# Two reciprocal roots moved from GpSimd to ScalarE, and the order of the last stores

**Profile.** The page is one execution under the profiler, slowest core; times in us unless marked ns, Lnnn a source line. Parts: engine busy times, 40 slices in busy tenths (PEclk is TensorE's granted clock), DMA queues, the critical chain, the costliest instruction groups (busy, mean ns, idle before and its releaser), DMA issues.

```text
span 408.4 us, 6574 instructions; the slowest of 8 cores (406.3 to 408.4 us)
## 1 busy us (share of the span) xinstructions
PE 392.9 (96%) x2322; PEld 342.0 (84%) x2322; DVE 270.2 (66%) x560; ACT 264.7 (65%) x448; POOL 176.4 (43%) x147
## 2 busy tenths in 40 slices
PE   5999999999999999999999999999999999999993
PEld 5999988788799989988787888888888888888882
DVE  2827989788899999877466777677767323232324
ACT  3667878879987875389364777777777433443334
POOL 4596365567788888300002423322233242224224
PEclk9699999899999999999999999999999999999998
DMA  7963694434445411346733476656666665666532
GB/s 195 322 214 138 183 305 172 172 139 142 167 138 190 154 57 51 124 135 216 249 125 126 133 273 181 194 179 191 198 184 181 201 201 168 203 202 203 159 104 104
DMA packets 20186, 71.17 MB, mean 174 GB/s; under 512 B 2249, under 2 KB 2458, under 8 KB 20154
## 3 DMA queue, kind: packets, MB, share of 16 engines
q1 hardware_dynamic: 20154, 70.75, 54.2%
HBM read 69.69 MB, written 1.05 MB: 173 GB/s over the span
## 4 chain that ended last, share of the span: by engine, by line
PE 74%; DVE 11%; ACT 7%; DMA 3%; issue 3%; POOL 1%; SPq 0%; POOLq 0%; ACTq 0%; DVEq 0%
PE acc L112 16%; PE acc L113 15%; PE acc L114 15%; PE acc L1891 14%; PE acc L1893 7%; DVE w_lo L1050 2%; ACT w_hi L681 2%; DMA first_raw<-first 2%; DMA w_raw<-w_units 1%; PE acc L1875 1%; PE acc L1799 1%; PE acc L1798 1%; ACT xn_hi L726 1%; DVE wk_lo L1265 1%; DVE acc L1038 1%
## 5 line engine op out<-in xcount | busy, mean ns | idle before, releaser
L681 ACT ACTIVATE w_hi<-w_raw 128x1024 fp32r<-128x1024 f32 x94 | 99.2, 1058 | 60.4 <-PE acc L114 53.4
L528 POOL TENSOR_TENSOR w_lo<-w_raw,w_hi 128x1024 fp32r<-128x1024 f32 x29 | 71.7, 2473 | 130.3 <-ACT w_hi L681 130.3
L1050 DVE TENSOR_TENSOR w_lo<-w_raw,w_hi 128x1024 fp32r<-128x1024 f32 x65 | 81.5, 1261 | 69.8 <-ACT w_hi L681 68.9
L1891 PE MATMUL acc<-hT,w_hi 128*128 128x512 f32 x240 | 84.8, 399 | 0.0
L1893 PE MATMUL acc<-hT,w_lo 128*128 128x256 f32 x240 | 67.4, 281 | 0.0
L1891 PEld LDWEIGHTS acc<-hT,w_hi 128*128 128x128 f32 x240 | 45.1, 188 | 11.3
L1038 DVE SCALAR_TENSOR_TENSOR acc<-u_sb,const_cols,acc 128x256 f32<-128x256 f32 x116 | 50.7, 482 | 0.0
L113 PE MATMUL acc<-w_lo,ff_hi 128*128 128x512 f32 x128 | 49.8, 389 | 0.0
L112 PE MATMUL acc<-w_hi,ff_hi 128*128 128x512 f32 x128 | 49.8, 389 | 0.0
L114 PE MATMUL acc<-w_hi,ff_lo 128*128 128x512 f32 x128 | 49.8, 389 | 0.0
L1893 PEld LDWEIGHTS acc<-hT,w_lo 128*128 128x128 f32 x240 | 45.3, 189 | 0.0
(11 more groups left out here) (255 smaller groups left out, 856.1 us busy)
## 6 DMA issues: line engine op xcount, KB each, us to landing
w_raw<-w_units SPq DMA_DIRECT2D x94, 512.0 KB, 4.4
xt_raw<-x_tr SPq DMA_DIRECT2D x14, 512.0 KB, 3.7
xn_raw<-x_nat SPq DMA_DIRECT2D x14, 512.0 KB, 3.7
first_raw<-first SPq DMA_DIRECT2D x2, 560.0 KB, 7.7
own_nat<-x_nat SPq DMA_DIRECT2D x2, 512.0 KB, 13.8
h_sb<-x_nat SPq DMA_DIRECT2D x2, 512.0 KB, 8.6
out<-hn SPq DMA_DIRECT2D x4, 256.0 KB, 2.3
first_raw<-first SPq DMA_DIRECT2D x3, 280.0 KB, 9.4
```

The costliest lines, as they stand in the source:

```text
L528: nc.gpsimd.tensor_tensor(w_lo[:, slot, :], w_raw[:, slot, :], w_hi[:, slot, :].bitcast(F32), ALU.subtract).then_inc(w_lo_ok[slot], 1)
L681: nc.scalar.activation(w_hi[:, slot, :], w_raw[:, slot, :], ACT.Copy).then_inc(w_hi_ok, 1)
L1050: nc.vector.tensor_tensor(w_lo[:, slot, :], w_raw[:, slot, :], w_hi[:, slot, :].bitcast(F32), ALU.subtract).then_inc(w_lo_ok[slot], 1)
L1891: nc.tensor.matmul(acc[:, B_UP[i % 4], :], hi[:, cols(k)], hT[:, k, :, :], start=(k == 0), stop=False, skip_group_check=True)
```

**Timings so far.**

- time, median of 2 runs: 410.21 us (409.99 to 410.42)
- the profiled execution's own time: 410.11 us
- its span, slowest core (all cores): 408.4 us (406.3 to 408.4)
- TensorE busy: 392.9 us, 96%
- VectorE busy: 270.2 us, 66%
- ScalarE busy: 264.7 us, 65%
- GpSimd busy: 176.4 us, 43%
- chain that ended last: TensorE 74%, VectorE 11%, ScalarE 7%, DMA 3%, GpSimd 1%
- mean granted TensorE clock of the slowest core: 0.984

**Task.**

```python
def rmsnorm(x, g):
    xf = x.astype(jnp.float32)
    y = xf * lax.rsqrt(jnp.mean(xf * xf, axis=-1, keepdims=True) + EPS)
    return (y * g.astype(jnp.float32)).astype(x.dtype)
...
    for l in range(DEPTH):
        xn = rmsnorm(h, norm1_g[l])
        proj = jnp.einsum('bsd,de->bse', xn, w_in[l])
...
        hn = rmsnorm(h, norm2_g[l])
        ff = jnp.square(jax.nn.relu(jnp.einsum('bsd,df->bsf', hn, w_mlp_in[l])))
        h = h + jnp.einsum('bsf,fd->bsd', ff, w_mlp_out[l])
    return rmsnorm(h, final_norm_g)
```

**Change tried.** The two roots named above are computed on ScalarE as exp(-0.5 ln(sum + epsilon)), in two activations with a semaphore between them, instead of GpSimd's add and power. GpSimd keeps its `root` helper for the roots of the other tokens and of the second norm. The own root stands right behind ScalarE's last sum of own squares and ahead of the high part of the unit ("gate", 1). In the tail, the root of tile 0 stands ahead of the square of tile 1's first half, and the root of tile 1 ahead of ScalarE's last scaling. Of each tile the stores are issued in the other order: VectorE's half (columns 512 to 1023) first.

```diff
--- before.py
+++ after.py
@@ -290,7 +290,7 @@
         xo_hi_ok = sem("xo_hi_ok")
         xo_lo_ok = sem("xo_lo_ok")
         own_sq = sem("own_sq")
-        own_add = sem("own_add")
+        own_ln = sem("own_ln")
         own_rs = sem("own_rs")
         diag_ok = sem("diag_ok")
         okz_pe = sem("okz_pe")
@@ -390,7 +390,7 @@
         h2_ok = sem("h2_ok")
         f_sq = sem("f_sq")
         f_eps = sem("f_eps")
-        f_add = sem("f_add")
+        f_ln = sem("f_ln")
         f_rs = sem("f_rs")
         f_gain_p = sem("f_gain_p")
         f_gain_v = sem("f_gain_v")
@@ -509,7 +509,7 @@
             for u in range(UNIT_AT["up", 8], NU):
                 load_unit(u)
             for t in range(TT):
-                for b, ready in enumerate((fin_a, fin_v)):
+                for b, ready in ((1, fin_v), (0, fin_a)):
                     sp.wait_ge(ready, t + 1)
                     sp.dma_start(out[t * P:(t + 1) * P, cols(b, 512)], hn[:, t, cols(b, 512)]).then_inc(out_st, 16)
             sp.wait_ge(out_st, 16 * 2 * TT)
@@ -613,8 +613,6 @@
             mk(nc.gpsimd.memset(qe_head[:, :, :, :, :], 0.0))
             mk(nc.gpsimd.memset(probs[:, :, :, :], 0.0))
 
-            pool.wait_ge(own_sq, TT + 1)
-            root(rstd_own[:, :], ssq_own[:, :], eps_col[:, :].broadcast_to([P, TT + 1]), TT + 1, (own_add, 1), own_rs)
             w_lows(("gate", 1))
             level_masks(0)
             w_lows(("gate", 2))
@@ -666,9 +664,6 @@
                 pool.wait_ge(h2_ok, 2 * t + 1)
                 nc.gpsimd.tensor_tensor(hn[:, t, 0:512], h_sb[:, t, 0:512], gf_row[:, 0:512],
                                         ALU.mult).then_inc(f_gain_p, 1)
-                pool.wait_ge(f_sq, 2 * t + 2)
-                pool.wait_ge(f_eps, t + 1)
-                root(rstd_f[:, t:t + 1], ssq_f[:, t, 1:2], eps_f[:, t:t + 1], 1, (f_add, t + 1), f_rs)
 
         @block.scalar
         def _(act):
@@ -679,6 +674,12 @@
                 if u >= RING:
                     act.wait_ge(w_used, u - RING + 1)
                 nc.scalar.activation(w_hi[:, slot, :], w_raw[:, slot, :], ACT.Copy).then_inc(w_hi_ok, 1)
+
+            def root(rms, sums, eps, log, done):
+
+                nc.scalar.activation(rms, sums, ACT.Ln, bias=eps).then_inc(log[0], 1)
+                act.wait_ge(*log)
+                nc.scalar.activation(rms, rms, ACT.Exp, scale=-0.5).then_inc(done, 1)
 
             def own_square(t):
                 act.wait_ge(own_ld[t], 16)
@@ -790,9 +791,11 @@
                 own_square(t)
             w_high("in", 0)
             own_square(TT)
+            act.wait_ge(own_sq, TT + 1)
+            root(rstd_own[:, :], ssq_own[:, :], eps_col[:, :], (own_ln, 1), own_rs)
             w_high("gate", 1)
-
             act.wait_ge(own_rs, 1)
+
             for t in range(TT + 1):
                 nc.scalar.activation(diag[:, t, :], ident[:, :], ACT.Copy, scale=rstd_own[:, t:t + 1]).then_inc(diag_ok, 1)
             for t in range(TT):
@@ -1009,11 +1012,18 @@
                 nc.scalar.activation(hn[:, t, 0:512], hn[:, t, 0:512], ACT.Identity,
                                      scale=rstd_f[:, t:t + 1]).then_inc(fin_a, 1)
 
+            def last_root(t):
+                act.wait_ge(f_sq, 2 * t + 2)
+                act.wait_ge(f_eps, t + 1)
+                root(rstd_f[:, t:t + 1], ssq_f[:, t, 1:2], eps_f[:, t:t + 1], (f_ln, t + 1), f_rs)
+
             last_square(0, 0)
             last_square(0, 1)
+            last_root(0)
             last_square(1, 0)
             last_scale(0)
             last_square(1, 1)
+            last_root(1)
             last_scale(1)
 
         @block.vector
```

**After the run.** The kernel needs nearly the same time, 0.29% more.

The change made the kernel slower by a little: 411.16 us against 410.01 us, a ratio of 1.0029 with a 95% interval of 1.0023 to 1.0035. The times are medians of 28 and 27 runs; the ratio leaves out the few runs in which the cores of one die showed a lower clock. The prediction, 410.1 us within 409.5 to 410.7, missed it, on the slow side.

A forecast was written before the change was run, and what follows sets the result against it. TensorE, busy 96% of the span, was taken to bound the kernel. Early root counted as nothing; the tail's freed 0.55 us mostly taken back by the stores, about 0.1 us gained: 410.1 us, range 409.5 to 410.7.

The forecast's parts named there:

- the early root costs nothing: Own root near the start: two small activations fit ScalarE's 0.55 us idle hole before a weight arrives; counted as nothing.
- logarithm and exponent free about 0.55 us: Tail: they need some 0.5 us against 1.07 us waiting for GpSimd, so both engines start scaling about 0.55 us earlier.
- the way to a slower kernel that the prediction thought strongest: Tail: compiler puts a 1.28 us table load before logarithm or exponent, about 412.5 us; slower by over 2% given 0.01.
- four stores end to end, started late, end where they did before: Final stores: data start at about 404.6, four transfers take 2.7 us and end at 407.3, against 407.4.
- about 0.1 us gained, no more: End of the stores: the freed 0.55 us and VectorE's 0.24 us lead only fill the hole moved by the late first store.

**Why the prediction was wrong.**

The prediction was a gain of 0.1 us; the kernel lost 1.15 us. The main cause is that what follows the arithmetic at the end became longer. The new order lets the first store start 1.1 us later, which used up the shorter root. An instruction fetch that ScalarE's extra instructions pushed among the stores made their data end at 6.33 us instead of 5.68. And the engines' last exchange takes 0.3 us longer. Times below run from the start of VectorE's last sum to the end, as the mean of eight cores: 6.52 us before, 7.43 us after.

- **That the early root costs nothing: right, as far as the runs resolve it.** It fits into a stretch in which ScalarE waits for a weight. With that root alone moved the kernel took 0.9995 of the time before (0.9982 to 1.0008), and the tail 6.49 us.
- **That logarithm and exponent free about 0.55 us: right in kind, mis-sized.** It is 0.47 us. From the end of ScalarE's last read-out to its scaling there were 1.07 us and now are 0.60 us, where the prediction had some 0.5: the logarithm takes 0.30 us, the exponent 0.20, and three short gaps 0.1. No table load was inserted, so the way to a slower kernel that the prediction thought strongest, a table load of 1.28 us in front of them, did not happen.
- **That four stores end to end, started late, end where they did before: nearly right for the data, if no fetch is there.** With the fetch moved out of the way by forty idle ScalarE instructions, data of the four stores ran from 2.73 to 5.74 us. That is 3.0 us and not the 2.7 of four times 0.68, and ends 0.06 us behind the kernel before, where the prediction had 0.1 us ahead of it. But this is also what the order throws away: with the same roots, no fetch and the old order, the data end at 5.21 and the tail is 6.34 us against 7.01. The order costs 0.67 us there. With the roots left on GpSimd the turned order costs 0.43 us (6.95 against 6.52).
- **That the stores then end as reckoned, with "about 0.1 us gained, no more": this step failed.** It put at nothing whatever else might use the DMA engines while the stores run. ScalarE's instructions come in fetches of 8 KB, one about every 128 of its recorded instructions. The eight extra ones (701 in place of 693) carry it as far as one more fetch, at its 700th, and this starts 0.1 us behind its last activation, while the stores run back to back. One DMA engine of 16 then falls behind, the third issue is held for 0.95 to 1.54 us on five of eight cores (0.45 us otherwise), and the data end at 6.33 us. The same kernel with forty idle activations on ScalarE in an earlier, idle stretch has the fetch 35 us earlier, no held issue, data until 5.74 us and a tail of 7.01 us: the fetch costs 0.42 us. With the old order the same edit takes the tail from 7.07 to 6.34 us, 0.73 us. That the idle activations act by nothing but the fetch was not tried by forty of them in the kernel before; eight of them there left the tail at 6.53 us. The Trainium skill, "Runtime: NRT & Kernel Launch", Instruction fetch mechanics, says that a sequencer fetches its next block over a DMA queue of its own, and that the cost of it is mostly hidden. The trace agrees that fetches do not stand on the queue of the stores (q14 and q1). The cost is not hidden here: the stores pay 0.42 to 0.73 us for it, though ScalarE itself has nothing left to do. "DMA: Bandwidth & Descriptors" in the Trainium skill, Queues, rings and completion order, has each DMA engine serve its queues in turn, packet by packet. That fits what is seen: this fetch took 0.52 to 1.25 us on the eight cores, and the one that comes ahead of the stores in the kernel before, where nothing competed, 0.31 to 0.51 us.
- **A term that was missing: the end of the program.** From the last data to the end there are 0.84 us before, 1.13 us in the kernel with roots on ScalarE, old order and no fetch. The last wait of SyncE for the other engines grows from 0.2 to 0.5 us in every kernel without the final roots on GpSimd, and in no other; in the records GpSimd, which closes that exchange, takes 0.37 to 0.40 us for it and not 0.08. Why is open. An instruction fetch starts 0.6 us or more past the end in these kernels, but no run tried whether it has to do with it.

The steps follow three comparisons. From the kernel before to the one with the roots on ScalarE, the old order and no fetch: -0.47 us (root) and +0.29 (closing exchange). From there to the new order: +0.67. From there to the fetch among the stores: +0.42. The sum is 0.91 us, the tail's growth from 6.52 to 7.43, and it is so by construction; in another sequence the shares differ, as with the fetch present in both the order costs 0.36 us (7.07 to 7.43). The time grew by 1.15 us with an interval of 0.94 to 1.44 us (0.0023 to 0.0035 of 410), so the tail accounts for most of it. The rest, some 0.2 us, stays open: by single profiles the stretch ahead of the tail differs by more than that from run to run (VectorE's last sum starts at 400.7 us in the kernel before and at 400.7 to 401.4 us in the others, on the mean of cores).

The times order the kernels nearly in the same way, though each interval is wide and most of them overlap: roots on ScalarE, old order, fetch away 0.9994; the same with the fetch 1.0012; new order alone 1.0009; new order with the roots and the fetch away 1.0017; the full change 1.0029. The shares of fetch and order rest on the traces more than on these times, since the kernels with the fetch and the same ones with the fetch moved away were timed in separate sets of runs.

**What to carry to other kernels.**

At the end of a kernel, treat the stores as a queue of their own: issue each as soon as its data exist, since here a first store that started 1.1 us late was not won back when the rest ran back to back. When instructions are moved from one engine to another, look at the instruction fetches in the queue table of the profile before and after; a fetch among transfers that somebody waits for can cost more than the move saves, and idle instructions in an earlier stretch move it away. A view of DMA throughput that ends in some slices at a sixteenth of the peak says that one engine lags.

**What the runs showed of the hardware that was not expected.**

- An 8 KB instruction fetch beside back-to-back stores of 256 KB left one of 16 DMA engines behind by up to 1.15 us (27 GB/s for five slices of 0.23 us). With a hole of about 0.7 us between two stores shortly behind it, the same fetch left the last data where they were on seven of eight cores, and 0.28 us later on one.
- An issue of a store on SyncE's queue took 0.33 to 0.49 us, but up to 1.54 us in the changed kernel, and 1.63 us with tile 0's stores back in the old order, when several were in flight and one engine lagged.
- From the last landing to the end of the program there were 0.40 to 0.41 us on every core in the four kernels with the final roots on GpSimd, and 0.69 to 0.72 us on every core in the five without them.
- On ScalarE a logarithm of 128x1 with a bias column takes 0.30 us, an exponent 0.20 us.
